# Experts' sums with channels in the partitions, and one loop for all groups of experts

**Profiler page.** One profiled execution on the slowest core, in us unless ns is written; L12 is line 12 of the kernel. 1 busy time (PEld: TensorE's weight loads), 2 busy tenths in 40 slices (PEclk: granted clock), 3 DMA queues, 4 the chain that ended last, 5 costly groups with the idle time before them and its releaser, 6 DMA issues.

```text
span 2808.1 us, 44601 instructions
## 1 busy us (share of the span) xinstructions
PE 2578.8 (92%) x17906; PEld 1957.1 (70%) x17906; DVE 1011.0 (36%) x2406; ACT 828.9 (30%) x1424; POOL 901.9 (32%) x373
## 2 busy tenths in 40 slices
PE   8999999999999999999988899999888779999996
PEld 7997567999999766799988444444467674444443
DVE  3412433543441153454155433232235443232323
ACT  4431212544443131344442212221124522122112
POOL 6870002788788100378865000000025320000000
PEclk9999988999999999999999899999988989999998
DMA  7555412554554522246454899999853149999994
GB/s 240 165 163 143 135 38 71 167 171 158 178 174 160 143 100 51 91 154 191 158 151 172 331 421 421 421 421 421 348 177 120 31 184 404 421 422 421 421 421 195
DMA packets 287883, 644.07 MB, mean 229 GB/s; under 512 B 35584, under 2 KB 209792, under 8 KB 238336
## 3 DMA queue, kind: packets, MB, share of 16 engines
q1 hardware_dynamic: 284672, 635.79, 61.2%
q10 hardware_dynamic: 2176, 3.15, 0.4%
q0 software_dynamic: 896, 3.15, 0.4%
HBM read 637.85 MB, written 4.19 MB: 229 GB/s over the span
## 4 chain that ended last, share of the span: by engine, by line
PE 79%; DMA 10%; DVE 6%; ACT 2%; issue 1%; SPq 0%; ACTq 0%; POOL 0%; DVEq 0%
PE bank L558 37%; DMA wring<-in_exp_w 10%; PE bank L522 10%; PE bank L1084 6%; PE bank L1069 6%; PE bank L652 5%; PE bank L1095 3%; PE bank L1045 3%; PE bank L1058 3%; PE bank L740 1%; PE bank L591 1%; PE bank L813 1%; DVE ARENA L1923 1%; DVE XN_rounded L1531 1%; PE bank L532 1%
## 5 line engine op out<-in xcount | busy, mean ns | idle before, releaser
L1975 POOL TENSOR_TENSOR wring_rounded<-wring,wring_rounded 128x1024 fp32r<-128x1024 f32 (+1 forms) x336 | 873.5, 2612 | 319.2 <-ACT wring_rounded L1161 318.6
L558 PE MATMUL bank<-SQ_rounded,wring_rounded 128*128 128x272 f32 (+1 forms) x3456 | 647.3, 288 | 28.7 <-POOL wring_rounded L1975 17.8
L558 PEld LDWEIGHTS bank<-SQ_rounded,wring_rounded 128*128 128x128 f32 x3456 | 544.1, 190 | 31.0 <-POOL wring_rounded L1975 13.9
L558 PE MATMUL bank<-XN_rounded,wring_rounded 128*128 128x272 f32 (+1 forms) x1728 | 496.1, 287 | 0.0
L1161 ACT ACTIVATE wring_rounded<-wring 128x1024 fp32r<-128x1024 f32 (+1 forms) x336 | 374.7, 1116 | 351.5 <-PE bank L558 346.1
L558 PE MATMUL bank<-ARENA_rounded,wring_rounded 128*128 128x272 f32 (+1 forms) x3456 | 438.5, 289 | 9.5 <-DVE ARENA_rounded L1739 4.2
L558 PEld LDWEIGHTS bank<-ARENA_rounded,wring_rounded 128*128 128x128 f32 x3456 | 433.8, 191 | 12.6 <-DVE ARENA_rounded L1739 4.4
L558 PEld LDWEIGHTS bank<-XN_rounded,wring_rounded 128*128 128x128 f32 x1728 | 329.1, 190 | 0.1
L1084 PE MATMUL bank<-wring,ARENA 128*32 128x512 f32 x2048 | 246.3, 598 | 41.4 <-DVE ARENA L1923 30.3
L1429 ACT ACTIVATE ARENA<-bank 128x512 f32<-128x512 f32 x128 | 76.4, 597 | 671.3 <-PE bank L1084 671.3
L1069 PE MATMUL bank<-ARENA 64*128 64x512 f32 x1008 | 250.4, 615 | 0.0
(11 more groups left out here) (243 smaller groups left out, 2474.0 us busy)
## 6 DMA issues: line engine op xcount, KB each, us to landing
wring<-in_exp_w SPq DMA_DIRECT2D x256, 1024.0 KB, 18.2
ARENA<-in_exp_w SPq DMA_DIRECT2D x128, 1024.0 KB, 16.8
wring<-in_ffn_w_gate SPq DMA_DIRECT2D x44, 1024.0 KB, 5.4
wring<-in_ffn_w_up SPq DMA_DIRECT2D x44, 1024.0 KB, 8.0
wring<-in_ffn_w_down SPq DMA_DIRECT2D x32, 1408.0 KB, 6.3
wring<-in_w_in SPq DMA_DIRECT2D x14, 2048.0 KB, 7.9
wring<-in_conv_w_in SPq DMA_DIRECT2D x24, 512.0 KB, 5.5
wring<-in_attn_w_in SPq DMA_DIRECT2D x5, 2048.0 KB, 9.0
```

The source lines that it names most:

```text
L558: ins = nc.tensor.matmul(o, rounded(a_[:, k, cols]), rounded(x), start=(start and k == 0 and j == 0), stop=(stop and k == len(tiles) - 1 a ...
L1975: st.done(nc.gpsimd.tensor_tensor(rounded(low), low, part(high), ALU.subtract), wl_ready)
```

**Old kernel.**

| what | value |
|---|---|
| median of 3 runs | 2816.64 us (2814.9 to 2817.16) |
| the profiled execution, its own time | 2809.9 us |
| its span | 2808.1 us |
| TensorE busy | 2578.8 us (92%) |
| VectorE, ScalarE busy | 1011.0 us (36%), 828.9 us (30%) |
| chain that ended last | TensorE 79%, DMA 10%, VectorE 6% |

**Reference program.**

```python
def expert_block(args):
    xb, e = args
    h = jax.nn.silu(xb @ w1[e]) * (xb @ w3[e])      # 1024 -> 256
    return h @ w2[e]                                # 256 -> 1024
ys = lax.map(expert_block, (xs, blk_e)).reshape(R, D)
out = jnp.zeros_like(xt).at[row_tok].add(ys * row_w[:, None])
...
x = layer_norm(DEEPNORM_ALPHA * x + f, ln2_g[i], ln2_b[i])   # f: what the experts give
```

**Patch.** The put's product has its operands exchanged: the block's rows are the stationary operand and the put matrix the moving one, eight matmuls of 256 columns in place of four of 512, so the sums lie in the four banks with channels in the partitions, two tiles of 256 tokens to a bank. The copies to `YT` and the transposes go away; VectorE reads the banks when it adds the residual, in the order in which they are filled. The norm behind the experts uses banks 4 and 5 in place of 0 and 1. On TensorE, ScalarE and VectorE the two loops become one of 19 turns, with the condition in each turn, and the count of groups is loaded ahead of it; SyncE keeps two loops.

```diff
+PUT_ORDER = (0, 4, 1, 5, 2, 6, 3, 7)
+SUM_ORDER = (0, 1, 4, 5, 2, 3, 6, 7)
...
         def own_and_more(eng, l, group):
-            with eng.Fori(1, NG0) as i:
-                group(i)
             eng.wait_ge(ids_ready, l + 1)
             n = NG0 + eng.value_load(IDS[0:1, MORE:MORE + 1], min_val=0, max_val=NG - NG0)
-            with eng.Fori(NG0, NG) as i:
+            with eng.Fori(1, NG) as i:
                 with eng.If(i < n):
                     group(i)
             return n
...
-                def put(b, u, first, last):
+                def put_tile(k, u, first=False, last=False):
+                    r0, at = 64 * (k // 4), k % 2 * SEQ
+                    return nc.tensor.matmul(bank[k // 2][:, at:at + SEQ], YS[r0:r0 + 64, k % 4 * P:k % 4 * P + P],
+                                            PUT[r0:r0 + 64, u % 2, :], start=first and k % 2 == 0,
+                                            stop=last, skip_group_check=True)
+                def put(b, u, first):
                     pe.wait_ge(m.ys, b + 1)
                     pe.wait_ge(m.put, b + 1)
-                    for t in range(2):
-                        for dh in range(2):
-                            ins = nc.tensor.matmul(bank[2 * t + dh][:, :], PUT[64 * dh:64 * dh + 64, u % 2, t * P:(t + 1) * P],
-                                                   YS[64 * dh:64 * dh + 64, :], start=first, stop=last,
-                                                   skip_group_check=True)
+                    for k in PUT_ORDER:
+                        ins = put_tile(k, u, first)
                     ins.then_inc(m.added, 1)
...
-                for b in range(4):
-                    t, dh = b // 2, b % 2
-                    ins = nc.tensor.matmul(bank[b][:, :], PUT[64 * dh:64 * dh + 64, (GROUP - 1) % 2, t * P:(t + 1) * P],
-                                           YS[64 * dh:64 * dh + 64, :], start=False, stop=True, skip_group_check=True)
-                    st.done(ins, bank_full["act"][b])
-                    held[b] = "act"
-                for b in range(4):
-                    claim(b)
-                for k in range(KD):
-                    turns(4 + k % 4, "dve", "dve",
-                          [(bank[4 + k % 4][:, t * P:(t + 1) * P], YT[:, t, k * P:(k + 1) * P]) for t in range(2)])
+                for k in PUT_ORDER:
+                    ins = put_tile(k, GROUP - 1, last=True)
+                    if k % 2 == 1:
+                        st.done(ins, bank_full["dve"][k // 2])
+                        held[k // 2] = "dve"
...
-                for b in range(4):
-                    copy(YT[:, b // 2, b % 2 * 512:b % 2 * 512 + 512], b, bank[b][:, :])
...
-                for k in range(KD):
-                    sum_from(4 + k % 4, k)
+                for i, k in enumerate(SUM_ORDER):
+                    b, at = k // 2, k % 2 * SEQ
+                    if i % 2 == 0:
+                        st.need(bank_full["dve"][b])
+                    st.done(STT(R2[:, k, :], X2[:, k, :], ALPHA, bank[b][:, at:at + SEQ], ALU.mult, ALU.add), sum_tile)
+                    if i % 2 == 1:
+                        mark(bank_free["dve"][b])
...
             experts(0)
-            layer_norm(0)
+            layer_norm(4, SUM_ORDER)
```

More of the change, by code:

```diff
@@ L482, in build_model @@
         DG, ROWS, GS, PC, SLC, CMB = a(8, P), a(4, SEQ), a(2, P), a(GROUP), a(4), a(MORE)
-        YT, SCR8 = a(2, D), a(2, 8)
+        SCR8 = a(2, 8)
         W2B = a(GROUP, 2048)
@@ L596, in rms_norm, with layer_norm @@
                 column_means(7, "mean_d", rows(squares, n), "act")
-            def layer_norm(b):
+            def layer_norm(b, order=range(KD)):
                 claim(b)
-                for k in range(KD):
+                for i, k in enumerate(order):
                     st.need(sum_tile)
-                    ins = nc.tensor.matmul(bank[b][:, 0:SEQ], const("mean_d"), R2[:, k, :], start=(k == 0),
-                                           stop=(k == KD - 1))
+                    ins = nc.tensor.matmul(bank[b][:, 0:SEQ], const("mean_d"), R2[:, k, :], start=(i == 0),
+                                           stop=(i == KD - 1))
                 st.done(ins, bank_full["dve"][b])
@@ L1098, in group @@
                         if not (peeled and u == 0):
-                            put(b - 1, (u - 1) % GROUP, peeled and u == 1, False)
+                            put(b - 1, (u - 1) % GROUP, peeled and u == 1)
                 group(0)
@@ L1453, in _ @@
             experts(0)
-            layer_norm(0)
+            layer_norm(4)
             attention()
@@ L1957, in _ @@
             experts(0)
-            layer_norm(0, "ln2g", "ln2b", 0)
+            layer_norm(4, "ln2g", "ln2b", 0)
             x_at["attention"] = st.sent[x_tile]
@@ L1962, in _ @@
             experts(1)
-            layer_norm(0, "ln2g", "ln2b", 1)
+            layer_norm(4, "ln2g", "ln2b", 1)
             x_at["end"] = st.sent[x_tile]
```

**Effect.** Change in run time: -0.72%.

| | before | after |
|---|---|---|
| median of 5 runs | 2816.64 us (2812.32 to 2823.6) | 2796.62 us (2793.38 to 2802.67) |
| ratio | | 0.9928, 95% interval 0.9911 to 0.9945 |
| span of the profiled execution | 2808.1 us | 2795.2 us |
| last weights landed to end of the mean's matmuls, layer 0 | 25.71 us | 14.90 us |
| the same, layer 1 | 25.75 us | 14.89 us |

Both stretches behind the last weights shrink by 10.8 us, 21.7 us together. The profiled spans differ by only 12.9 us, mainly because the code ahead of the experts, which the change does not touch, took 7.4 us longer in the second profile (its first gather starts at 1570.24 us against 1562.87); over the seven kernels profiled here that start lies anywhere from 1559.25 to 1575.73 us.

What follows compares the result with a forecast made beforehand. Weight transfers were taken to bound the experts' loop, so the gain lay behind the last one: 2 x 5.8 = 11.6 us over both layers, less about 2 us for the extra weight loads, giving 2807 us, range 2798 to 2820.

Steps and rivals of the forecast that it cites:

- Nothing that gets shorter inside the loop shortens the layer; the gain lies behind the last transfer: Experts' loop: weight transfers set the pace, TensorE's reserve is about 5 us a layer; gain only in the serial stretch afterwards.
- Copies and transposes go, 4.8 us a layer: Between last put and mean's matmuls: VectorE adds from the banks during the put, the matmuls follow directly, removing 4.8 us.
- The gap between the loops shrinks by 1 us: Gap of 5.16 us between the loops: the count's load moves where weights hide it, four skipped turns stay; estimated 1 us.
- Twice the weight loads cost the loop up to 0.1 us a block, 2 us in all: Put in the loop: twice the loads, half the columns each; 0 to 0.1 us more a block, mostly inside the reserve.
- The rival, in which the loads do not hide: Put in the loop: grows by 0.4 us, 20 us a layer lost, about 2845 us; slower overall was given 0.14.

**Why the prediction was right in direction and wrong in size.**

The 20 us come from the two stretches between the last weights and the end of the mean's matmuls, each 10.8 us shorter. The main cause is the single loop: at its end TensorE no longer jumps over a second loop body that never ran, where it waited for code. The gap there is 3.6 us shorter, and as the clock no longer falls in it, the matmuls behind it are 2.7 us shorter, together 6.3 us of the 10.9 in layer 1. The sums' new layout, which makes the copies and transposes unnecessary, gives the other 4.6. In layer 1 the terms are:

| term | before | after | gain |
|---|---|---|---|
| gap between the last turn's put and the last down | 5.16 us | 1.56 us | 3.60 us |
| last down and last put, clock 0.50 before and 1.00 after | 5.77 us | 3.10 us | 2.67 us |
| copies, transposes, residual between put and mean | 4.79 us | 0 | 4.79 us |
| the mean's matmuls | 3.47 us | 3.67 us | -0.20 us |

- "Nothing that gets shorter inside the loop shortens the layer; the gain lies behind the last transfer": the gain does lie there. The loop runs at 421 GB/s before and after, and the stretches behind it account for 21.7 us. Nothing inside the loop got shorter, so the first half was not tested.
- "Copies and transposes go, 4.8 us a layer": right. The put's end and the first matmul of the mean were 4.79 us apart and now touch; the mean itself takes 0.2 us longer.
- "The gap between the loops shrinks by 1 us": this step failed. The prediction took the gap for the load of the count plus four skipped turns and let the turns stay. The gap shrank by 3.6 us. The load is worth 0.7 us, as a second load behind the single loop showed (1.56 to 2.26 us). The rest is code: before, the skipped turns jump over a second copy of the group's body that has never run. With both loops kept and the count loaded ahead of them, the gap was 4.81 us in the layer where two packets of instruction code came, one after the other, and 1.76 us in the layer where one came, which started 0.5 us ahead of the gap. With both loops and the load between them the gap was 5.37 us in layer 1, with two packets, and 2.69 us in layer 0, with one; with the second body then emptied it was 2.21 and 2.45 us, and no packet fell into it. In the single loop the body that is jumped over has just run, and no packet falls into the gap. At all six layer ends that have the second body the gap ends 1.8 to 2.3 us after the last packet starts. The Trainium skill states such a rule in "Runtime: NRT & Kernel Launch", section "Instruction fetch mechanics": code arrives in blocks of 16 KiB, and a taken branch out of the blocks at hand waits for a fetch. The traces agree: in the kernel before the instruction queue moved 1.69 MB in 103 packets, 16.4 KB each, and the gaps end behind such packets.
- The prediction had no term for the clock: the second step that failed. The 5.16 us in which TensorE had nothing to do let the granted clock fall from 1.00 to 0.50, and the down and put behind it ran at half speed: 1.98 and 3.79 us in place of 1.10 and 2.00. That the gap and not the sums brings this back was shown by the single loop with the old copies and transposes: gap 1.29 us, clock 1.00, down 1.10 us, 6.8 us less a layer. The two levels are those of the Trainium skill, "TensorE: Matmul & The Clock Gate", section "What's actually happening": 1.2 GHz after idling and 2.4 GHz when busy. These rows agree: 0.50 behind the idle 5.16 us, 1.00 in the busy loop ahead of it.
- "Twice the weight loads cost the loop up to 0.1 us a block, 2 us in all": did not come in that size. A put takes 2.00 us against 1.99: its sixteen loads of 64 rows fit in 1.60 us beside its matmuls, where the price used came from loads of 128 rows, 0.13 us each. From the first gather to the last weights the loop took 460.54 us against 460.04 in layer 0 and 460.71 against 460.33 in layer 1, so at most 0.9 us were lost in both. The rival, in which the loads do not hide, a put grows by 0.4 us and the time is 2845 us, fell with it.

So the term of 1 us a layer should have been 3.6 + 2.7 = 6.3 us, and the loss of 2 us at most 0.9. With those the sum is 2 x (4.8 + 6.3 - 0.2) - 0.9 = 20.9 us and 2796 us, against 2796.62 measured. With the loop alone changed the kernel took 2801.02 us, with the sums alone 2805.18 (before: 2816.44 beside them). The two stretches shrank by 13.6 us with the loop alone and by 11.4 with the sums alone, together more than the 21.7 us of the whole change, mainly as the kernel with the sums alone also had a shorter gap in one layer (2.69 us against 5.54).

What stays open: why one layer has two packets at the end of its loops and the other only one, in the two kernels in which the layers differ. Where the borders of the 16 KB packets fall in each layer's code would explain it, but no run moved them alone. The profile does not say for which engine a packet is; that TensorE waited for these is argued from the times at which its gaps end, and from the run in which the code was taken out. Emptying the second body also moves the code behind it, so it is not shown which of the two was fetched. Every gap was read from one profiled execution of its kernel. Of the 1.56 us that remain, the share of the skipped turns was not measured.

**What to carry to other kernels.**

A gap that the profile calls "issue", behind the end of a loop, is worth a look at the instruction queue, from a few us ahead of the gap: a packet shortly before the gap's end is a sign that code was waited for (here the gaps ended 1.8 to 2.3 us after the last one started). Here a rare path folded, under a condition, into the loop that had already run avoided it. Price a gap on TensorE together with the matmuls behind it: if the granted clock drops in the gap, they are longer too (here 5.77 us in place of 3.10). Where a loop is bound by transfers, look for the serial stretch behind the last one, and write sums in the layout that the next stage reads.

**What the runs showed of the hardware that was not expected.**

- The clock does not go by the length of the gap alone. It stayed at 1.00 behind the five gaps of 1.29 to 1.76 us and fell behind all four of 4.81 to 5.54 us. Of five gaps between 2.21 and 2.69 us it fell behind two (2.21 and 2.69) and stayed behind three (2.26, 2.28 and 2.45), though TensorE was busy for 5.72 to 5.77 of the 5.8 us ahead of each of the five. In the gap of 4.81 us the clock still stood at 1.00, and it fell in the matmuls right behind it (0.57 over the last down).
- With a second loop body in the code, a gap ended 1.8 to 2.3 us after the start of the last 16 KB instruction packet, at all six layer ends measured. Gaps with two such packets, 3.1 to 3.5 us apart, took 4.81 to 5.54 us; gaps with one took 1.76 and 2.69 us. At the eight layer ends without that body no 16 KB packet came, and the gaps took 1.29 to 2.45 us.
- A load of a register from on-chip memory held TensorE back by only 0.7 us (a gap of 2.26 us in place of 1.56).
- Sixteen weight loads of 64 rows by 128 columns took 1.60 us in one put and cost it nothing visible, at full clock; at 0.50 the same loads spread over 3.06 us.
